# Weights cast inside the DMA, and the next tile's first projections moved ahead of W_up

### What is the reference?

```python
h = rmsnorm(x, ln_mix)
z = h @ w_in                       # q | k | v | g | pu | gate logits, 5632 columns
# retention: rotary q and k; 4 heads, chunks of 128 tokens
scores = einsum('bnchd,bnmhd->bnhcm', qc, kc) * inner_decay   # gamma^(c-m), 0 for m > c
inner  = einsum('bnhcm,bnmhe->bnche', scores, vc)
chunk_kv = einsum('bnmhd,hm,bnmhe->nbhde', kc, zeta, vc)      # zeta = gamma^(127-m)
state  = state * gamma**128 + chunk_kv
cross  = einsum('bnchd,hc,nbhde->bnche', qc, xi, prev_states) # xi = gamma^(c+1)
ret    = inner + cross
ret_n  = (ret - mean) * rsqrt(var + EPS) * gn_gain            # per head
y_ret  = (silu(g) * ret_n) @ w_ret_up
y_pool = multiscale_pool(pu, pool_w, pool_scale) @ w_pool_up  # causal windows 2, 4, 8, 16
mixed  = sigmoid(gA) * y_ret + sigmoid(gB) * y_pool
x = x + mixed @ w_o
x = x + square(relu(rmsnorm(x, ln_mlp) @ w_up)) @ w_down      # 4096 wide
out = rmsnorm(x, ln_final)
```

### What was edited?

- The casts from float32 to bf16 are done by DMAs that GpSimd issues straight from the float32 weights into the ring. Tiles 0 and 1 cast all 32 chunks and tile 2 the even ones. The odd chunks of tile 1 and the even ones of tile 2 are also stored from the ring to the scratch; all later loads come from there. There is no staging, and no engine converts.
- The gains are no longer in the weights: the normalisation multiplies x by a gain row, GpSimd multiplies silu(g) by the gain of the group norm, and ScalarE scales the pool's output.
- A new order of chunks: the pool and q projections of tile t+1 (chunks CPU and CQ) come after W_o and before W_up of tile t. The four transposes of the W_up input stand between them.
- The decays: v is scaled once by gamma^(128-m), one mask for each head carries the causal zero and gamma^-128, and the factor that is left for each row is taken up in the epsilon of the group norm. The products with diagonal matrices become plain transposes, and v is kept in one scaled copy instead of two copies.
- Reciprocal square roots are powers of -0.5 on GpSimd instead of ScalarE's square root with VectorE's reciprocal, and instead of a Newton chain on VectorE.
- x is loaded and the output stored block by block by SyncE. In W_up, one square in four is GpSimd's, where it was one in two; the buffer before the square has four slots instead of two.

```diff
+def chunk_order():
+    seq = [(0, CPU), (0, CQ)]
+    for t in range(NT):
+        seq += [(t, CK), (t, CV), (t, CV + 1), (t, CG), (t, CG + 1)]
+        seq += [(t, CGT + i) for i in range(4)]
+        seq += [(t, CPL), (t, CRU0), (t, CRU1), (t, CWO), (t, CWO + 1)]
+        if t < NT - 1:
+            seq += [(t + 1, CPU), (t + 1, CQ)]
+        seq += [(t, CUP + j) for j in range(8)]
+        seq += [(t, CDN + j) for j in range(8)]
+    return seq
+def is_cast(i):
+    t, j = CHUNKS[i]
+    return t < 2 or (t == 2 and j % 2 == 0)
+def is_stored(i):
+    t, j = CHUNKS[i]
+    return (t == 1 and j % 2 == 1) or (t == 2 and j % 2 == 0)
...
+            def free_slot(q, i):
+                if i >= NRING:
+                    q.wait_ge(*chunk_used(i - NRING))
+                    if is_stored(i - NRING):
+                        q.wait_ge(c_store[i % NRING], 16 * stores_before(i))
... PE, between the merge and W_up
+                out_proj(t)
+                if not last:
+                    wait_normed(n1(t + 1))
+                    proj_pu(t + 1)
+                    norm_tr(n2(t), 0)
+                    norm_tr(n2(t), 1)
+                    proj_q(t + 1, (0,))
+                    norm_tr(n2(t), 2)
+                    proj_q(t + 1, (1,))
+                    norm_tr(n2(t), 3)
+                    proj_q(t + 1, (2, 3))
+                ffn_up(t)
+                ffn_down(t)
... PE, q and k
-                    ins = pe.matmul(pv[:, h, :], lhsT=src[tb][:, h * 128:(h + 1) * 128], rhs=dg[:, h, :], start=True, stop=True)
+                            ins = pe.transpose(out=pbv[:, b, h, :], in_=src[tb][:, h * 128:(h + 1) * 128], identity=ident[:])
... ACT, v
-                    act.activation(out=vv[:, tb, i * 512:(i + 1) * 512], in_=pb[:], func=AF.Copy)
                     for hl in range(2):
                         h = 2 * i + hl
-                        ins = act.activation(out=vz[:, tb, h * 256:(h + 1) * 256], in_=pb[:, hl * 256:(hl + 1) * 256],
+                        ins = act.activation(out=vv[:, tb, h * 256:(h + 1) * 256], in_=pb[:, hl * 256:(hl + 1) * 256],
                                              func=AF.Copy, scale=vzs[:, h:h + 1])
... POOL
+            def cast(upto):
+                while cast_next[0] <= min(upto, len(CHUNKS) - 1):
+                    i = cast_next[0]
+                    cast_next[0] += 1
+                    if is_cast(i):
+                        free_slot(pool, i)
+                        pool.dma_start(out=ring[i % NRING][:], in_=wall_d[CHUNKS[i][1]]).then_inc(c_cast[i % NRING], 16)
+            def after(t, j):
+                cast(PLACE[t, j] + NRING)
+            def group_rstd(t, tb):
+                ...
+                rs_link(pool.tensor_tensor(out=gu, in0=mv[:, :, 1], in1=epsg, op=ALU.add))
+                ...
+                pool.tensor_tensor(out=gr, in0=gu, in1=mhalf, op=ALU.pow).then_inc(g_gr, 1)
... POOL, order in W_up and W_down
+                for j in range(8):
+                    square_up(t, 4 * j)
+                    after(t, CUP + j)
+                    if j % 2 == 1 and not last:
+                        pooling(t + 1, j // 2)
+                for j in range(8):
+                    after(t, CDN + j)
... SP
-            for j in range(NCH):
-                for p in range(4):
-                    ...
-                    sp.dma_start(out=stg[p], in_=wall_d[j][:, p * 1024:(p + 1) * 1024]).then_inc(c_stage[p], 16)
-                if j > 0:
-                    store_chunk(j - 1)
+            for i, (t, j) in enumerate(CHUNKS):
+                if not is_cast(i):
+                    free_slot(sp, i)
+                    first = next(k for k in range(i) if CHUNKS[k][1] == j and is_stored(k))
+                    sp.wait_ge(c_store[first % NRING], 16 * stores_before(first + NRING))
+                    sp.dma_start(out=ring[i % NRING][:], in_=wscr_d[j]).then_inc(c_ring[i % NRING], 16)
+                if is_stored(i):
+                    sp.wait_ge(*chunk_here(i))
+                    sp.dma_start(out=wscr_d[j], in_=ring[i % NRING][:]).then_inc(c_store[i % NRING], 16)
```

More of the change, by code:

```diff
@@ L59, in build_program @@
         krot = [sb("krot%d" % i, [128, 512], BF16) for i in range(NTB)]
[L60 to L61 removed]
+        qT = sb("qT", [128, NTB, H, 128], BF16)
+        kT = sb("kT", [128, NTB, H, 128], BF16)
         sT = [sb("sT%d" % i, [128, H, 128], BF16) for i in range(2)]
@@ L83, in build_program @@
         c_out = [sem("c_out%d" % i) for i in range(2)]
-        c_stage = [sem("c_stage%d" % i) for i in range(4)]
+        c_ring = [sem("c_ring%d" % i) for i in range(NRING)]
+        c_cast = [sem("c_cast%d" % i) for i in range(NRING)]
         c_store = [sem("c_store%d" % i) for i in range(NRING)]
[L86 to L92, removed]
@@ new lines, in build_program @@
+        g_mlpw = cf[:, 2652:3676]
+        g_gnw = cf[:, 3676:4700]
+        ssq = [stat[:, 12 * i:12 * i + 4] for i in range(2)]
+        nu = [stat[:, 12 * i + 4:12 * i + 8] for i in range(2)]
+        nr = [stat[:, 12 * i + 8:12 * i + 12] for i in range(2)]
+        fs, fu, fr = stat[:, 24:28], stat[:, 28:32], stat[:, 32:36]
+        bst = stat[:, 36:60].rearrange("p (h s) -> p h s", h=H)
+        mv = stat[:, 60:68].rearrange("p (h s) -> p h s", h=H)
+        gu, gr, nmr = stat[:, 68:72], stat[:, 72:76], stat[:, 76:80]
@@ new lines, in features, with proj_pu, proj_q @@
+            def features(w, cb, rhs, pb, nk=8):
+                for kc in range(nk):
+                    ins = pe.matmul(pb[:], lhsT=w[:, kc, cb * 128:(cb + 1) * 128], rhs=rhs[:, kc, :], start=kc == 0, stop=kc == nk - 1)
+                return ins
+            def proj_pu(t):
+                w = chunk(t, CPU)
+                for cb in range(4):
+                    features(w, cb, hT, bank(("pu", t, cb), a_pu, 4 * t + cb + 1)).then_inc(p_pu, 1)
+            def proj_q(t, tbs):
+                w = chunk(t, CQ)
+                for tb in tbs:
+                    tokens(w, tb, bank(("q", t, tb), d_rot, 8 * t + tb + 1)).then_inc(p_q, 1)
@@ new lines, in proj_k, with proj_v, proj_g @@
+            def proj_k(t):
+                w = chunk(t, CK)
+                for tb in range(NTB):
+                    tokens(w, tb, bank(("k", t, tb), d_rot, 8 * t + 4 + tb + 1)).then_inc(p_k, 1)
+            def proj_v(t, i):
+                w = chunk(t, CV + i)
+                for tb in range(NTB):
+                    tokens(w, tb, bank(("v", t, i, tb), a_v, 8 * t + 4 * i + tb + 1)).then_inc(p_v, 1)
+            def proj_g(t, i):
+                w = chunk(t, CG + i)
+                for tb in range(NTB):
+                    tokens(w, tb, bank(("g", t, i, tb), a_g, 8 * t + 4 * i + tb + 1)).then_inc(p_g, 1)
@@ new lines, in proj_gate, with qk_tr @@
+            def proj_gate(t, i):
+                w = chunk(t, CGT + i)
+                for cb in range(4):
+                    blk = 4 * i + cb
+                    features(w, cb, hT, bank(("gate", t, blk), a_gate, 16 * t + blk + 1)).then_inc(p_gate, 1)
+            def qk_tr(t, isk):
+                src = krot if isk else qrot
+                for pair in range(2):
+                    pb = bank(("qk", t, isk, pair), a_qk, 4 * t + 2 * isk + pair + 1)
+                    pbv = pb[:].bitcast(BF16).rearrange("p (b h c) -> p b h c", b=2, h=H)
+                    for b in range(2):
+                        tb = 2 * pair + b
+                        pe.wait_ge(g_rot, 8 * t + 4 * isk + tb + 1)
+                        for h in range(H):
+                            ins = pe.transpose(out=pbv[:, b, h, :], in_=src[tb][:, h * 128:(h + 1) * 128], identity=ident[:])
+                    ins.then_inc(p_qk, 1)
@@ new lines, in merge @@
+                    pe.matmul(pb[:], lhsT=pwb[:, g, :], rhs=pyp[:, g, :], start=True, stop=True).then_inc(p_yp, 1)
+                wpl = chunk(t, CPL, 4)
+                wr0 = chunk(t, CRU0)
+                pe.wait_ge(a_yp, 4 * t + 4)
+                for cb in range(4):
+                    features(wpl, cb, pyp, bank(("pl", t, cb), d_m2, 8 * t + cb + 1), 4).then_inc(p_pl, 1)
+                pe.wait_ge(d_gT, 4 * t + 4)
+                for cb in range(4):
+                    features(wr0, cb, gatedT, bank(("ret", t, cb), d_m1, 8 * t + cb + 1)).then_inc(p_ret, 1)
@@ L428, in pe_program @@
             pe.wait_ge(c_cb, 16)
-            pe.wait_ge(d_init, 1)
             for tb in range(NTB):
-                norm_b(0, tb)
-            for t in range(NT):
-                mixer(t)
+                norm_tr(0, tb)
+            wait_normed(0)
+            proj_pu(0)
+            proj_q(0, range(NTB))
+            pe.wait_ge(d_pwb, 1)
+            for t in range(NT):
+                last = t == NT - 1
+                proj_k(t)
+                qk_tr(t, 0)
+                proj_v(t, 0)
+                qk_tr(t, 1)
+                proj_v(t, 1)
+                scores_kv(t, 0)
+                proj_g(t, 0)
+                inner_cross(t, 0)
+                scores_kv(t, 1)
```

(242 more changed lines are left out.)

1254 lines of the change are left out of this document (447 added, 807 removed).

### What does the profiler show before the change?

One profiled execution on the slowest core, in us unless ns is written; L12 is line 12 of the kernel. 1 busy time (PEld: TensorE's weight loads), 2 busy tenths in 40 slices (PEclk: granted clock), 3 DMA queues, 4 the chain that ended last, 5 costly groups with the idle time before them and its releaser, 6 DMA issues.

```text
span 2297.5 us, 30124 instructions; the slowest of 8 cores (2280.8 to 2297.5 us)
## 1 busy us (share of the span) xinstructions
PE 1974.0 (86%) x9760; PEld 921.7 (40%) x9760; DVE 865.9 (38%) x1792; ACT 770.3 (34%) x1331; POOL 500.0 (22%) x519
## 2 busy tenths in 40 slices
PE   3677588787999889989899879999899889998897
PEld 1233233333444434434344334444344344443343
DVE  2474332363214632264313632145222742146311
ACT  2553442442405323152414424053322424044220
POOL 0131020232302321132202322023211322023220
PEclk9788799899999999999999999999999999999998
DMA  8967699524444244434344344442444343442242
GB/s 238 309 213 266 205 315 312 199 96 155 141 149 169 92 153 148 157 134 151 130 149 160 114 149 147 151 161 98 164 147 147 131 176 120 147 179 97 110 147 92
DMA packets 64967, 374.49 MB, mean 163 GB/s; under 512 B 6704, under 2 KB 6704, under 8 KB 32048
## 3 DMA queue, kind: packets, MB, share of 16 engines
q1 hardware_dynamic: 55296, 335.57, 42.0%
q0 software_dynamic: 9520, 37.00, 4.7%
HBM read 322.21 MB, written 50.33 MB: 162 GB/s over the span
## 4 chain that ended last, share of the span: by engine, by line
PE 66%; DMA 11%; DVE 10%; issue 5%; ACT 5%; DVEq 1%; POOL 0%; ACTq 0%; SPq 0%; POOLq 0%
PE ps L409 18%; PE ps L424 17%; PE ps L263 13%; DMA xs<-wall 10%; PE ps L272 7%; PE ps L363 5%; PE ps L370 2%; ACT junk L464 2%; DMA xs<-x 2%; DVE xs L854 2%; PE ps L393 1%; DVE stat L761 1%; PE ps L251 1%; DVE gated L786 1%; DVE St L751 1%
## 5 line engine op out<-in xcount | busy, mean ns | idle before, releaser
L409 PE MATMUL ps<-gat,ring 128*128 128x512 bf16 x2048 | 461.4, 389 | 28.3 <-ACT gat L612 24.9
L424 PE MATMUL ps<-ring,big 128*128 128x512 bf16 x2048 | 446.8, 381 | 10.0 <-ACT scr L630 5.6
L263 PE MATMUL ps<-ring,hT 128*128 128x512 bf16 x1536 | 339.7, 381 | 11.3 <-DVE scr L732 3.8
L272 PE MATMUL ps<-hT,ring 128*128 128x512 bf16 x1280 | 306.1, 398 | 39.4 <-ACT scr L540 37.8
L409 PEld LDWEIGHTS ps<-gat,ring 128*128 128x128 bf16 x2048 | 203.8, 100 | 284.1 <-issue 55.0
L424 PEld LDWEIGHTS ps<-ring,big 128*128 128x128 bf16 x2048 | 200.6, 98 | 253.4 <-issue 16.0
L1014 POOL TENSOR_TENSOR big<-scr 128x512 bf16<-128x512 f32 x128 | 137.7, 1076 | 549.7 <-ACT scr L630 549.7
L630 ACT ACTIVATE scr<-ps 128x512 f32<-128x512 f32 x256 | 150.4, 596 | 263.6 <-PE ps L409 228.2
L263 PEld LDWEIGHTS ps<-ring,hT 128*128 128x128 bf16 x1536 | 149.9, 98 | 189.7 <-issue 16.4
L464 ACT ACTIVATE junk<-xs 128x1024 bf16<-128x1024 f32 x96 | 101.6, 1058 | 341.5 <-DVE xs L854 261.6
L873 DVE TENSOR_TENSOR big<-scr 128x512 bf16<-128x512 f32 x128 | 96.8, 756 | 315.0 <-ACT scr L630 314.9
(11 more groups left out here) (95 smaller groups left out, 1831.7 us busy)
## 6 DMA issues: line engine op xcount, KB each, us to landing
ring<-wscr SPq DMA_DIRECT2D x224, 1024.0 KB, 4.9
xs<-wall SPq DMA_DIRECT2D x128, 512.0 KB, 8.7
wscr<-ring SPq DMA_DIRECT2D x32, 1024.0 KB, 10.8
xs<-x POOLq DMA_DIRECT2D x8, 2048.0 KB, 11.0
out<-xs POOLq DMA_DIRECT2D x8, 2048.0 KB, 9.5
cst<-cosT POOLq DMA_DIRECT2D x8, 128.0 KB, 10.6
cst<-sinT POOLq DMA_DIRECT2D x8, 128.0 KB, 10.2
cfs<-cf POOLq DMA_DIRECT2D x1, 768.0 KB, 11.1
```

What stands on the lines that cost most here:

```text
L263: ins = pe.matmul(pb[:], lhsT=hT[:, kc, tb * 128:(tb + 1) * 128], rhs=w[:, kc, :], start=kc == 0, stop=kc == 7)
L272: ins = pe.matmul(pb[:], lhsT=w[:, kc, cb * 128:(cb + 1) * 128], rhs=hT[:, kc, :], start=kc == 0, stop=kc == 7)
L409: ins = pe.matmul(pb[:], lhsT=w[:, kc, cb * 128:(cb + 1) * 128], rhs=h2T[:, kc, :], start=kc == 0, stop=kc == 7)
L424: ins = pe.matmul(pbs[tb][:], lhsT=aT[:, kc, tb * 128:(tb + 1) * 128], rhs=w[:, kcl, :], start=kc == 0, stop=kc == 31)
```

### How fast was the old version?

| what | value |
| --- | --- |
| time, median of 3 runs | 2357.61 us (2296.01 to 2526.02) |
| the profiled execution's own time | 2299.08 us |
| its span, slowest of 8 cores | 2297.5 us (cores: 2280.8 to 2297.5) |
| TensorE matmul busy | 1974.0 us (86%) |
| VectorE, ScalarE, GpSimd busy | 865.9 us (38%), 770.3 us (34%), 500.0 us (22%) |
| read from HBM, written | 322.21 MB, 50.33 MB |
| chain that ended last | TensorE 66%, DMA 11%, VectorE 10%, issue 5%, ScalarE 5% |

### Faster or slower?

Run time went down by 7.6%.

| what | before | after |
| --- | --- | --- |
| time, median of 4 runs | 2327.78 us | 2123.99 us (2117.78 to 2363.11) |
| ratio to before | | 0.9238, 95% interval 0.9181 to 0.9294 |
| the profiled execution, its span | 2299.08 us, 2297.5 us | 2117.78 us, 2116.2 us |
| TensorE matmul busy | 1974.0 us (86%) | 1923.4 us (91%) |
| VectorE, ScalarE, GpSimd busy | 865.9, 770.3, 500.0 us | 768.0, 644.5, 666.3 us |

The account below looks back on a forecast made before the run. DMA queues were taken to bound the first tile, TensorE a settled one. From the 2297 us span, 2297 - 120 + 31 - 60 - 5 + 30 is about 2175 us, range 2100 to 2280.

Parts of the forecast that it names:

- The first tile no longer stages its weights: Start and tile 0: without staging and 33.6 MB of stores, 300 us instead of 420, 120 us off.
- the 30 us for GpSimd: Added to the span: GpSimd issues each cast in order behind its own arithmetic and waits, 30 us longer.
- the tiles from 2 on with the tail: Six tiles from 2 on: 10 us less each, 60 in all, and 5 us less at the tail.
- Deferring the stores: Tile 0: the 33.6 MB of stores leave it, counted with the staging in the 120 us off.
- Tile 1 reads float32 again: Tile 1: 88 MB of chunks, stores and x take 297 us instead of 266, 31 more.
- Tile 2's traffic is hidden: Tile 2: moves 71 MB in 240 us, hidden.
- the settled tile: Six tiles from 2 on: reordered projections and freed ScalarE evictions save 10 us a tile, 60 in all.
- the wait for the normalised rows: Settled tiles: next tile's projections ahead of W_up cover this wait, 26.9 us in four tiles.
- the wait for the merge: Settled tiles: next tile's projections ahead of W_up cover most of this wait's 12.5 us.
- Fewer evictions on ScalarE: Settled tiles: dropping the diagonal products frees ScalarE evictions, counted within the 10 us a tile.
- The other side: Casts read at 200 GB/s: tiles 0, 1, 2 take 380, 400, 296 us, kernel near 2350; slower by over 2%: 0.08.

### Why was the prediction nearly right, and where it was not?

The forecast was 2175 us in a range of 2100 to 2280; the kernel took 2124 us, and its span fell from 2297.5 to 2116.2 us. The side and the range held. The main causes are two. The first tile no longer stages its weights: start and tile 0 took 114.5 us less. And a settled tile took 20 us less, two thirds of it because the next tile's first projections now fill a wait. Two terms of the sum were off by 30 us each, both too pessimistic: the 30 us for GpSimd did not come, and the tiles from 2 on with the tail gave 96 us where 65 were counted.

**Main cause, first part: the first tile no longer stages its weights. Right.** The forecast took start and tile 0 from 420 to 300 us; they took 305.5, and these 114.5 us are the largest part of the 181 us that the span lost. The reason was put as full DMA queues (0.98 busy between 40 and 120 us), from which the staging and the 33.6 MB of stores would go. Over the whole first tile the queues were 0.84 busy, and for the kernel's time only the staging counts. With the casts alone put into the old kernel (a kernel that leaves out the gains), all 32 stores still in the first tile and exactly the old 322.21 MB read and 50.33 MB written, tile 1 began at 344 us instead of 420 and the kernel lost 72 us (2297.5 to 2225.9). The DMA engines had been idle for 16% of the old first tile, most of it between 120 and 300 us, where loads waited up to 17.5 us for a buffer that ScalarE had yet to convert; with the casts they were idle for 2%. Another 19 of those 76 us came at the end of the tile, where the rows of tile 1 no longer wait for the staging to leave their buffer.

**Deferring the stores: no gain.** With the copy stored in tile 0 again, the changed kernel took a span of 2116.9 us against 2116.2: tile 0 63 us longer, tiles 1 and 2 46 and 20 us shorter. So 63 of the 114.5 us are time that the deferred stores only moved. Tile 0 need not have grown by that much: the old kernel with the casts alone did the same casts and stores in 25 us less, without the wait of 16.5 us for gate evictions that then stands behind tile 1's rows in the changed kernel.

**Tile 1 reads float32 again and becomes 31 us longer. Right in size, in part by luck:** 294.3 us against 265.5, with the DMA share at 0.91. The forecast divided bytes by a rate. Against the 246 us of its settled fellows the tile lost 48 us, however, and not all of it in the weight transfers: TensorE waited 20.7 us for casts, and 15.8 us in one wait that the sum does not contain. That wait and the piece of the chain behind it are these; the last fence is ScalarE's timeline (start us, us, instruction, and in brackets the idle time before it).

```profile
PE ps L344 <- ACT gat L524: 15.8, 1, 15.8
```
```profile
352.48 42.23 DMA out<-xs
396.12 14.64 DMA xs<-x
```
```profile
400.42 1.06 ACT L456 ACTIVATE junk<-xs 128x1024 bf16<-128x1024 f32 x1 [11.03 <-DMA xs<-x]
```

The output store of tile 0 needed 42 us in queues full of casts, where a store lands in 8.5 us by the median; the rows of tile 2 can only come into its buffer after it; and ScalarE stands 11 us at their square sum with gate evictions behind it. That is read from the trace; no run took it apart.

**Tile 2's traffic is hidden. Wrong by 20 us.** It took 266.7 us, and 246.3 with all casts and stores put into the first tile. TensorE's waits there were for loads from the scratch copy, above all:

```profile
PE ps L255 <- DMA ring<-wscr: 9.8, 2, 6.6
PE ps L249 <- DMA ring<-wscr: 6.9, 1, 6.9
PE ps L390 <- DMA ring<-wscr: 4.8, 1, 4.8
```

The forecast counted bytes (240 us of traffic in a 266 us tile), but the tile's own need had fallen to 246 us, and SyncE's queue runs in order: a store that waits for its cast holds up the loads behind it. In this tile that queue waited 194.6 us for casts. That the order of the queue is the reason is argued from the trace; no run changed it.

**Main cause, second part: the settled tile. Mechanism right, size half.** The forecast took 10 us a tile; a settled tile went from 266.3 to 246.2 us. With the next tile's projections put back behind W_down, and all else as changed, it took 259.4 us and the kernel a span of 2203.0 us: so 13 of the 20 us, and 87 us of the kernel (76 by the medians of comparable executions), are the new order. The forecast had counted on this order for the wait for the normalised rows, rightly (5.2 us a tile came back with the old order), and for most of the wait for the merge, wrongly (none of it came back). It left out two things. One is the clock. With the old order put back, TensorE stood still for the normalised rows just ahead of W_up, and the first 5.8 us of W_up ran at a granted clock of 0.50; its 256 products took 58.3 us. In the change the clock was 1.00 through all of W_up, and they took 55.3 us. These 3.0 us account for all of the busy time that the order saves (2.8 us a tile). The other is the retention, which waits 2.6 us a tile for ScalarE instead of 4.4; that the pooling, moved to a place where GpSimd is free, is the reason is argued, since no run moved the pooling alone.

**Fewer evictions on ScalarE: no gain shown.** The forecast let the lighter retention free ScalarE. With the third eviction of v put back, a settled tile stayed at 246 us on four of the eight cores and took 246.7 to 249.0 on the others, but TensorE's waits for ScalarE grew by 0.2 us a tile only. What the retention does owe to another engine is VectorE's order: with the norm of a block ahead of the next block's mask again, a settled tile took 249.3 us. Some 4 us of the 20 have no run behind them.

**30 us for GpSimd's casts in order behind its own work. Not there.** In the first tile TensorE waited once for a cast, 8.6 us, for a chunk of W_o whose ring slot was held until the end of the merge. The casts are issued four chunks ahead, and that covers GpSimd's own work. In tile 1 TensorE waited 20.7 us for casts, but GpSimd, ready to issue them, stood 83.3 us there for slots whose stores had not landed; that time belongs to the traffic of tile 1.

**The other side:** a cast that reads at 200 GB/s would have made the kernel slower. It did not come about. The casting queue took 72.0% of 16 engines in the first 319.3 us and wrote 38.10 MB, for which it read twice as much: 6.3 us of all engines for a chunk of 2.10 MB, or 331 GB/s. The Trainium skill ("DMA: Bandwidth & Descriptors", Specifications) states about 358 GB/s as the HBM limit of a core; the 331 GB/s of this trace is just under it.

### What carries over to other kernels?

Look at the idle share of the DMA queues in a load phase, not only at its bytes: staging that alternates with a conversion left them idle for 16% of the old first tile and held the buffer of the next rows, and removing it was worth 72 us at the same bytes. Moving traffic from one full tile to the next two was worth nothing here. Independent matmuls put into a serial stretch (here two projections between W_o and W_up) gain the wait that they fill and the clock after it (13 us a tile together with a shorter wait in the retention); count both.

### What did the runs show of the hardware that was not expected?

- A casting DMA cost about what its float32 read costs (6.3 us of all engines for 2.10 MB, where the forecast had taken 7.1 us from the plain float32 loads), and the profile's bytes count what it writes: the casts of the first tile, 37 of 1024 KB issued, stand in its page as 38.10 MB, while HBM read over the run rose from 322.21 to 373.90 MB. So a GB/s column of 147 in that tile, beside 270 before, does not mean a slower one; the DMA share does (0.81 and 0.84).
- GpSimd's power of -0.5 on 128x4 elements took 1011 ns, with 200 ns for the sum ahead of it. VectorE's Newton chain for the same values was ten instructions of 3.1 us together (404 + 170 + 518 + 170 + 2 x (354 + 248 + 336) ns).
- With the old order of projections, in W_up right after 6.7 us of waits, the granted clock was 0.50 for 5.8 us, and a product took 0.42 us; at 1.00, in the rest of the same W_up, it took 0.22 us.
